# Bfloat16 copies of late weights in HBM, and a new order of the branch groups, in an eight-core decoder block

## The edit

Three things are changed together.

**Copies in HBM.** While groups 2 to 61 of the input projection run, POOL's queue also makes bfloat16 copies of weights, from HBM to HBM: of the three last gates' weights, of all branch weights, and of the first three output groups' weights (`wl`, `wh`). They are 88 copies, each of 1 MB of float32 read and 0.5 MB of bfloat16 written, one and two in turn behind each group's four loads. The groups `gl`, `gh`, `br`, `wl`, `wh` then load their quarters from the copies, without a cast. The 13 groups `wo` still read float32.

**Another order.** `BRANCHES` becomes (0,0..3) and (0,15); then the pairs 4 to 14; then (1,0..3) and (1,15). The gates are made in another order, so that the three last ones are those of (0,0), (0,1), (0,2). These stay in their places and are used there, without a way through HBM.

**Held results and direct tiles.** The five gated results of the first run of groups are stored to `gate_hold` (`held_away`) and come back beside their second gate at the end. With the three gates that stay, this makes 34 stores and 34 loads of 1 MB through `gate_hold`, where 32 and 32 were. The five last merges write their tiles straight into BIG; only chunks 4 to 7 and 8 to 14 are reloaded from `mg_hold`.

```diff
+DIRECT = 5
+SPLIT = list(range(DIRECT - 1)) + [15]
+PAIRED = list(range(DIRECT - 1, 15))
+GATES = ([(0, _m) for _m in range(3, 16)] + [(1, _m) for _m in range(16)] + [(0, 0), (0, 1), (0, 2)])
+BRANCHES = ([(0, _m) for _m in SPLIT] + [(_b, _m) for _m in PAIRED for _b in range(2)] + [(1, _m) for _m in SPLIT])
...
+STAGED = ([("ws", _n, _h) for _n in range(3) for _h in range(4)] + STAGED
+          + [("wos", _n, _h) for _n in range(3) for _h in range(4)])
+STAGE_FROM = 4
+def staged_at(g):
+    return STAGED[3 * (g - STAGE_FROM) // 2:3 * (g + 1 - STAGE_FROM) // 2] if g >= STAGE_FROM else []
...
                 elif kind == "wl":
-                    t.wait_ge(lo_in[m], 32)
+                    if n == 0 and m == M3:
+                        t.wait_ge(m_tiles, 15)
+                    if DIRECT < 9:
+                        t.wait_ge(lo_in[m], 32)
...
             def br_gate(g, n):
-                v.wait_ge(gate_in[n % 4], gate_loaded(n))
+                gate = GATE_USE[n]
+                if n < IN_PLACE:
+                    v.wait_ge(gate_sig, 2 * (29 + n + 1 - FIRST))
+                else:
+                    v.wait_ge(gate_in[gate % 4], place_in(gate))
...
-                if m == 15:
-                    v.wait_ge(pe_prod, NT * NB)
+                if m in SPLIT:
+                    v.wait_ge(gate_in[held % 4], place_in(held))
+                    v.wait_ge(pe_prod, NT * (NA + LAST_ZERO + 1 if m < 15 else NB))
                     def dst(t):
-                        return tile(15, t)
+                        return tile(m, t)
...
+            def held_away(n):
+                dst = gate_d[2 * BRANCHES[n][1]]
+                s.wait_ge(g_mul, 4 * (n + 1))
...
+            for n in range(DIRECT):
+                held_away(n)
+                if n:
+                    s.wait_ge(held_out[(n - 1) % 4], held_stored(n - 1))
+                    place_back(n + 3)
...
                 if kind == "br":
-                    src = wbr_d[n][block_no]
-                elif kind in ("wl", "wh", "wo"):
+                    src = wbs_d[n][block_no]
+                elif kind in ("wl", "wh"):
+                    src = wos_d[n][block_no]
...
+            def stage(name, n, part):
+                if name == "wbs":
+                    dst = wbs_d[n][2 * part:2 * part + 2].rearrange("k (q a) c -> (k q) (a c)", a=2)
+                    src = wbr_d[n][2 * part:2 * part + 2].rearrange("k (q a) c -> (k q) (a c)", a=2)
...
+                p.dma_start(out=dst, in_=src, max_dma_last_dim=8192).then_inc(staged, 16)
...
             for g in range(2, NG):
+                if GROUPS[g] == ("gl", 29):
+                    p.wait_ge(staged, 16 * len(STAGED))
                 for which in RAW_ORDER:
                     weights_in(g, which)
+                for name, n, part in staged_at(g):
+                    stage(name, n, part)
```

More of the change, by code:

```diff
@@ L59, with place_in, merged_at @@
 NA = len(GROUPS)
-GATES = [(_n % 2, _n // 2) for _n in range(32)]
-BRANCHES = ([(0, 0), (0, 1), (1, 0), (1, 1)] + [(_n % 2, _n // 2) for _n in range(4, 28)]
-            + [(0, 14), (0, 15), (1, 14), (1, 15)])
+DIRECT = 5
[3 more added lines that the diff above has]
+BRANCHES = ([(0, _m) for _m in SPLIT] + [(_b, _m) for _m in PAIRED for _b in range(2)] + [(1, _m) for _m in SPLIT])
+MERGED = PAIRED + SPLIT
+LAST_ZERO = BRANCHES.index((0, 14))
+GATE_USE, HELD_USE, PLACE_USER = [], {}, []
+for _n, (_b, _m) in enumerate(BRANCHES):
+    GATE_USE.append(len(PLACE_USER))
+    PLACE_USER.append(("gate", _n))
+    if _b == 1 and _m in SPLIT:
+        HELD_USE[_n] = len(PLACE_USER)
+        PLACE_USER.append(("held", _n))
+    elif _b == 1:
+        HELD_USE[_n] = GATE_USE[_n - 1]
+IN_PLACE = 3
+def place_in(use):
+    loads = len([u for u in range(IN_PLACE, use + 1) if u % 4 == use % 4])
+    return (32 if use % 4 == 3 else 16) * loads
+def merged_at(n):
+    return MERGED.index(BRANCHES[n][1])
 GROUPS += [("br", _n) for _n in range(32)]
@@ L98 @@
 RAW_ORDER = ("22", "21", "12", "11")
+STAGED = ([("wbs", _n, _h) for _n in range(32) for _h in range(2)])
+STAGED = ([("ws", _n, _h) for _n in range(3) for _h in range(4)] + STAGED
[3 more added lines that the diff above has]
+    return STAGED[3 * (g - STAGE_FROM) // 2:3 * (g + 1 - STAGE_FROM) // 2] if g >= STAGE_FROM else []
 def has_halo(g):
@@ L180, in build_program @@
         gate_in = [semaphore(f"gi{i}") for i in range(4)]
+        held_out = [semaphore(f"he{i}") for i in range(4)]
         lo_in = [semaphore(f"lo{i}") for i in range(NT)]
@@ L253, in build_program, with place_quadrant, held_stored @@
         PIECES = [WR[:, (8 + i) * WSLOT + 1024:(9 + i) * WSLOT].bitcast(F32) for i in range(3)] + [PWf[:, 512:1024]]
-        GATE_BUF = [None, WB, WA, PLf]
-        def gate_quadrant(n, th, ch):
-            if n % 4 == 0:
+        PLACES = [WB, WA, PLf, None]
+        def place_quadrant(use, th, ch):
+            if use % 4 == 3:
                 return PIECES[2 * ch + th]
[L259 to L264, removed]
+            return quadrant(PLACES[use % 4], th, ch)
+        def held_stored(use):
+            stores = len([n for n in range(DIRECT) if n <= use and n % 4 == use % 4])
+            return (32 if use % 4 == 3 else 16) * stores
+        XR = [WA, PLf, WB]
         def dest(g, th, ch):
@@ L787, in br_gate @@
                     for ch in range(2):
-                        q = gate_quadrant(n, th, ch)
+                        q = place_quadrant(gate, th, ch)
                         mul(q, q, dest(g, th, ch)).then_inc(g_mul, 1)
@@ L805, in br_gate @@
                     for ch in range(2):
-                        add(dst(RAW_TILE[th, ch]), gate_quadrant(n0, th, ch), gate_quadrant(n, th, ch)).then_inc(m_raw, 1)
-                v.wait_ge(m_raw, 4 * (m + 1))
+                        add(dst(RAW_TILE[th, ch]), place_quadrant(held, th, ch), place_quadrant(gate, th, ch)).then_inc(m_raw, 1)
+                v.wait_ge(m_raw, 4 * (j + 1))
                 tiles_of(dst, m_tiles)
@@ L1000, in residual, with place_back @@
                 s.dma_start(out=XR[n % 3][:, 0:4 * TH], in_=x_d[n]).then_inc(xr_in[n % 3], 16)
-            def gates_back(n):
+            def place_back(use):
+                what, n = PLACE_USER[use]
                 br, m = BRANCHES[n]
-                if n % 4:
-                    s.dma_start(out=GATE_BUF[n % 4][:, 0:4 * TH], in_=gate_d[2 * m + br]).then_inc(gate_in[n % 4], 16)
+                src = gate_d[2 * m + (br if what == "gate" else 0)]
+                if use % 4 < 3:
+                    s.dma_start(out=PLACES[use % 4][:, 0:4 * TH], in_=src).then_inc(gate_in[use % 4], 16)
                     return
-                g4 = gate_d[2 * m + br].rearrange("q (i c) -> q i c", i=4)
-                s.dma_start(out=SHARED3, in_=g4[:, 0:3]).then_inc(gate_in[0], 16)
-                s.dma_start(out=PIECES[3], in_=g4[:, 3]).then_inc(gate_in[0], 16)
+                g4 = src.rearrange("q (i c) -> q i c", i=4)
+                s.dma_start(out=SHARED3, in_=g4[:, 0:3]).then_inc(gate_in[3], 16)
+                s.dma_start(out=PIECES[3], in_=g4[:, 3]).then_inc(gate_in[3], 16)
+            def held_away(n):
+                dst = gate_d[2 * BRANCHES[n][1]]
+                s.wait_ge(g_mul, 4 * (n + 1))
+                if n % 4 < 3:
+                    s.dma_start(out=dst, in_=PLACES[n % 4][:, 0:4 * TH]).then_inc(held_out[n % 4], 16)
+                    return
+                g4 = dst.rearrange("q (i c) -> q i c", i=4)
+                s.dma_start(out=g4[:, 0:3], in_=SHARED3).then_inc(held_out[3], 16)
+                s.dma_start(out=g4[:, 3], in_=PIECES[3]).then_inc(held_out[3], 16)
             def at_group(kind, n):
@@ L1023, in sync_program @@
                     lo_in[m], 16)
[L1024 to L1029, removed]
             for m in range(NT):
@@ new lines, in sync_program, with merged_out @@
+            s.wait_ge(held_out[(DIRECT - 1) % 4], held_stored(DIRECT - 1))
+            place_back(DIRECT + 3)
+            def merged_out(j):
+                m = MERGED[j]
+                s.wait_ge(m_tiles, j + 1)
+                s.dma_start(out=mg_d[:, :, m * TH:(m + 1) * TH].rearrange("t q c -> q t c"), in_=STG3).then_inc(mg_out, 16)
+            for n in range(DIRECT, 32):
+                br, m = BRANCHES[n]
+                j = merged_at(n)
+                if n == LAST_ZERO and DIRECT < 9:
+                    s.wait_ge(mg_out, 16 * (9 - DIRECT))
+                    for t in range(NT):
+                        s.wait_ge(pe_prod, NT * (NA + n) + t + 1)
+                        s.dma_start(out=TILES[:, DIRECT - 1:8, t],
+                                    in_=mg_d[t][:, (DIRECT - 1) * TH:8 * TH].rearrange(
+                                        "q (p c) -> q p c", p=9 - DIRECT)).then_inc(lo_in[t], 16)
+                if br == 0:
+                    continue
+                if n < 30:
+                    s.wait_ge(m_raw, 4 * (j + 1))
+                    for use in sorted((GATE_USE[n], HELD_USE[n])):
```

(13 more changed lines are left out.)

45 lines of the change are left out of this document (20 added, 25 removed).

## What the kernel has to compute

```python
h = rmsnorm(x, norm_w)
proj = h @ w_in                                  # 4096 -> 20480 columns
u_p, z_p, u_c, b_c, c_c, z_c, g_logit = split(proj)
y_pool = causal_multiscale_pool(u_p, pool_w) * pool_scale * silu(z_p)
y_conv = b_c * (causal width-3 conv of c_c * u_c) * silu(z_c)
br = [y_pool @ w_branch[0], y_conv @ w_branch[1]]        # 2048 -> 4096 columns each
gates = sigmoid(g_logit + gate_b)                        # one 4096-wide gate per branch
merged = gates[0] * br[0] + gates[1] * br[1]
out = rmsnorm(x + merged @ w_out, final_norm_w)
```

## Where the time went without the edit

| what | us |
|---|---|
| median of 3 runs | 3066.32 (3064.19 to 3185.64) |
| profiled execution, span of its slowest core (3) | 3050.5 |
| spans of the 8 cores | 3027.2 to 3050.5 |
| TensorE busy | 2816.9 (92%) |
| VectorE busy | 1778.2 (58%) |
| DMA engines, POOL queue / SP queue | 51.2% / 19.7% of the span |

### Its profile

The page is one execution under the profiler, slowest core; times in us unless marked ns, Lnnn a source line. Parts: engine busy times, 40 slices in busy tenths (PEclk is TensorE's granted clock), DMA queues, the critical chain, the costliest instruction groups (busy, mean ns, idle before and its releaser), DMA issues.

```text
span 3050.5 us, 39289 instructions; the slowest of 8 cores (3027.2 to 3050.5 us)
## 1 busy us (share of the span) xinstructions
PE 2816.9 (92%) x14250; PEld 1284.2 (42%) x14250; DVE 1778.2 (58%) x2431; ACT 468.9 (15%) x706; POOL 285.2 (9%) x544
## 2 busy tenths in 40 slices
PE   0899999999999999999999999998699997799990
PEld 0344444444444444444444444443244443344440
DVE  7854555554574557455443343436589995666656
ACT  4301111111101111111111111112011111111110
POOL 0000000000000000000000000011111111000000
PEclk9999999999999999999999999999899998899995
DMA  9556566566656565656666666689999989777749
GB/s 267 76 106 112 87 96 104 89 111 96 100 91 113 89 106 88 112 88 96 115 132 130 128 135 129 131 128 213 247 216 220 216 199 229 184 173 174 180 126 358
DMA packets 157946, 441.51 MB, mean 145 GB/s; under 512 B 12096, under 2 KB 67776, under 8 KB 141120
## 3 DMA queue, kind: packets, MB, share of 16 engines
q0 software_dynamic: 77760, 237.01, 51.2%
q1 hardware_dynamic: 80000, 201.98, 19.7%
HBM read 583.52 MB, written 92.41 MB: 222 GB/s over the span
## 4 chain that ended last, share of the span: by engine, by line
PE 83%; SPq 5%; DMA 5%; DVE 5%; issue 1%; ACT 0%; DVEq 0%; ACTq 0%
PE ps L329 82%; SPq L1022 2%; DMA BIG<-x 1%; SPq L1051 1%; DVE PL L906 1%; DMA mg_hold<-STG 1%; DMA gate_hold<-BIG 1%; PE ps L408 1%; DVE BIG L566 1%; SPq L1058 1%; DVE BIG L959 1%; SPq L1032 1%; DMA BIG<-gate_hold 1%; DMA BIG<-ys_hold 0%; PE ps L324 0%
## 5 line engine op out<-in xcount | busy, mean ns | idle before, releaser
L329 PE MATMUL ps<-BIG,WR 128*128 128x512 bf16 x12320 | 2721.7, 380 | 74.0 <-DMA BIG<-ys_hold 32.2
L329 PEld LDWEIGHTS ps<-BIG,WR 128*128 128x128 bf16 x12320 | 1203.3, 98 | 1546.7 <-issue 109.1
L566 DVE TENSOR_TENSOR WR<-WR 128x2048 bf16<-128x2048 bf16 (+1 forms) x396 | 402.9, 1040 | 47.0 <-PE ps L324 47.0
L566 DVE TENSOR_TENSOR BIG<-ps,SV 128x512 f32<-128x512 f32 x292 | 194.4, 686 | 346.1 <-PE ps L329 327.4
L1102 POOL DMA_DIRECT2D WR<-win x324 | 170.9, 530 | 1824.8 <-PE ps L329 1732.5
L569 DVE TENSOR_TENSOR WR<-WR 128x2048 bf16<-128x2048 bf16 (+1 forms) x264 | 273.8, 1037 | 0.0
L324 PE MATMUL ps<-hh,WR 128*128 128x16 bf16 x1536 | 262.0, 171 | 3.6 <-ACT PL L469 3.6
L534 ACT ACTIVATE SV<-ps 128x512 f32<-128x512 f32 x132 | 78.8, 597 | 1156.1 <-PE ps L329 1048.4
L656 DVE TENSOR_TENSOR SV<-SV,ps 128x512 f32<-128x512 f32 x132 | 90.4, 685 | 277.3 <-ACT SV L558 277.0
L566 DVE TENSOR_TENSOR SV<-ps,SV 128x512 f32<-128x512 f32 x216 | 143.6, 685 | 110.9 <-PE ps L329 103.6
L664 DVE TENSOR_TENSOR SV<-SV,ps 128x512 f32<-128x512 f32 x132 | 90.4, 685 | 189.4 <-PE ps L329 189.4
(11 more groups left out here) (78 smaller groups left out, 739.7 us busy)
## 6 DMA issues: line engine op xcount, KB each, us to landing
WR<-win POOLq DMA_DIRECT2D x300, 512.0 KB, 7.2
WR<-wbr POOLq DMA_DIRECT2D x128, 256.0 KB, 7.4
BIG<-x SPq DMA_DIRECT2D x27, 1024.0 KB, 16.3
gate_hold<-BIG SPq DMA_DIRECT2D x26, 1024.0 KB, 4.0
WR<-wo POOLq DMA_DIRECT2D x52, 512.0 KB, 8.2
BIG<-gate_hold SPq DMA_DIRECT2D x16, 1024.0 KB, 13.0
ys_hold<-STG SPq DMA_DIRECT2D x16, 896.0 KB, 19.8
BIG<-ys_hold SPq DMA_DIRECT2D x14, 1024.0 KB, 20.7
```

Source lines behind the costliest of these rows:

```text
L329: ins = t.matmul(bank(g, name)[:, 0:TH], w[:, k * 128:(k + 1) * 128], operand(g, m, k), start=fresh and k == 0, stop=k == K - 1, skip_grou ...
L566: return v.tensor_tensor(out=out, in0=in0, in1=in1, op=ALU.add)
```

## On the chip

The kernel now needs 2.9% less time.

| | us |
|---|---|
| changed kernel, two of four executions | 2978.16 and 2980.74 |
| kernel before, three of four executions on the same chip | 3064.19 to 3068.66 |
| ratio (95% interval) | 0.9713 (0.9692 to 0.9734) |
| profiled execution of the changed kernel | 2980.74, span of its slowest core (1) 2979.2 |

The change makes the kernel faster by 2.9%. 2992 was predicted.

What follows compares the result with a forecast made beforehand. TensorE was taken to run gapless at full clock where fed, losing 89.4 us in two late dips. Span 3050.5 - 89.4 + 7.0 + 3 + 2 + 3 = 2976, plus 15.8, gave 2992 us; range 2976 to 3040.

Steps and rivals of the forecast that it cites:

- The dips: TensorE's two late stretches, 2105.6 to 2240 and 2500 to 2680 us, losing 44.2 and 44.4; 89.4 us lost in all.
- The 2 and 3 us left in the two dips: Loss expected to remain after the change: 2 us in the first dip, 3 us in the second.
- bfloat16 loads: In the branch pairs, weights read without cast cost 2.87 us per MB, not 6.26, saving 3.6 of every 12.09 us.
- The rival of a fixed price: bfloat16 does not make a weight quarter cheaper, so only the order helps: 3012 us, chance 0.08.
- The copies: 88 HBM copies at 3.5 us of DMA time each, 308 us in all, hidden in free time before 1680 us.
- The free 559 us: DMA time unused by both queues in the stretch up to 1680 us, enough for copies up to 6.35 us each.
- The store of branch inputs: Copies delay this store by up to 7.0 us; four such places cost about a microsecond each, 3 us put.
- The run of merges: Six merges in a row at the end, VectorE rounds of 13.87 us: TensorE waits 7.0 us in all.
- Late double loads: Third rival: the last five groups' paired loads push the first direct merges 5 us back, 3005 to 3020 us, chance 0.14.
- the second rival: bfloat16 quarters are no cheaper, their engine time being a fixed price; only the order helps: 3012 us, chance 0.08.
- The sum of 2976: Forecast span in us: 3050.5 - 89.4 + 7.0 + 3 + 2 + 3.
- The 15.8 us on top: Added to the forecast span to reach the time, because the median stood 15.8 us above the profiled span.

Runs made afterwards that it cites:

- first series: The changed kernel's first timing on one chip: 2978.16 and 2980.74 us in undisturbed executions, ratio 0.9713 to the kernel before.
- The order alone: Against the changed kernel: new order, held results and direct tiles kept, but no copies, every quarter read from float32; 3045.64 us in one execution.
- second series: The changed kernel again, unchanged, on another chip: 2973.39 to 2975.06 us, ratio 0.9729 to the kernel before.

## Looking back

### Why the prediction was right, and where it was not

- **The dips.** 89.4 us to win was right: the last matmul ends 7.6 and 14.9 us above the end without loss. The 2 and 3 us left in the two dips were too cautious. Neither trace has any wait for BIG.
- **bfloat16 loads.** The mechanism was right, the term mis-sized: 3.51 and 3.16 us per MB landed where 2.87 was put, so a half group's quarters save 2.9 to 3.3 of 12.09 us, not 3.6. It was enough. The rival of a fixed price is refuted: a quarter of 0.262 MB costs 0.8 to 0.9 us of engine time, and 1.6 in float32. By the fixed 2.0 us of the Trainium skill (DMA: Bandwidth & Descriptors, "Anatomy of one DMA — SWDGE (gpsimd) path"), taken as engine time, it could not be under 2.0. The same section of the Trainium skill puts most of the 2.0 us down to completion latency, and the trace agrees with that reading.
- **The copies.** 3.5 us was too low: 4.35 to 5.2, between that and the value of 5.5 for reading and writing end to end. The free 559 us, from which the 6.35 us a copy came, agree with the runs: one set is free, two cost 207 us. The quarters land in 9.1 us, as forecast (about 10), and the DMA share is 0.88 (0.83 was said).
- **The store of branch inputs.** Right in kind: VectorE waits for it four times, 56.2 us in all, and in the kernel before not once. TensorE loses 1.46 us at one of four places in one series and nothing in the other, where 3 us were put. At that place VectorE wrote STG at 274.00, not 265.75; that the 1.46 us follow from it is argued, since the trace names no releaser for them:

```profile
274.00 2.73 DVE L771 SCALAR_TENSOR_TENSOR STG<-ps,prm_sb,BIG 128x512 bf16<-128x512 f32 x4 [18.17 <-DMA ys_hold<-STG]
```

- **The run of merges.** 1.6, 1.8, 1.8 and 1.8 us were forecast, 7.0 in all. Where no gate is late, the waits are 1.63, 1.63, 1.73 and 1.52 behind a first 0.76 that was not forecast. From the first of these starts on, the groups begin 13.88, 13.87, 13.98 and 13.76 us apart, together 7.1 us more than four times 12.09. So the mechanism and the pace, read from one round of before, were right, and one wait was missed.
- **Late double loads.** The third rival, with 0.14, came true in part: 5.0 us of VectorE's time and 3.6 us of lower clock on the first series' slowest core, none in the second, so a few us instead of 13 to 28.
- **The order alone** was expected at 3012 in the second rival and measured at 3046. The step that failed is the assumption that only the two named waits would stay: the store of merged tiles behind two gate loads, the residual and the gates behind the reloads were not looked for with the float32 price. In the changed kernel that store still lands in 18.2 us, but VectorE does not wait for it.
- **From span to time.** The sum of 2976 lies between the spans of 2971.8 and 2979.2. The 15.8 us on top were wrong, and are why 2992 is too high: the term set the median of three runs against the span of another execution. Every profiled execution here whose time is known took 1.5 to 2.0 us more than its own slowest span (2980.74 and 2979.2; 3187.53 and 3186.0). The rest was the kernel's spread between executions: the kernel before alone goes from 3049.66 to 3069.3 on the chip of the second series.
- **The sum of the span was in part lucky.** It put 15 us on top of 2961.1: 5 in the dips, 7 for the merges, 3 at the stores. The first series has 14.9 up to the last matmul, but of other parts: nothing in the dips, 1.46 at a store, and the rest from the merges, the late gates and the clock. Behind the last matmul it has 3.2 more (84.9 us to the end, 81.7 before), for which there was no term. In the second series it is 7.6 and 3.1.

The time lies in the range of 2976 to 3040 on the first chip and 1 to 3 us below it on the second, where the kernel before was also faster.

### What to carry to other kernels

Where a reload and a casting stream share the DMA engines, price the stretch in engine time per MB and queue, by what is read: a stretch with spare engine time earlier may pay for a cheaper stream later, up to a price that can be worked out. A new order moves every store and load relative to its neighbours in the queue, so what lands behind what is to be read from the order for each of them, not only for the waits that one hopes to remove. Set a sum made on a span against the time of that same execution.

### What the runs showed of the hardware

A copy from HBM to HBM with a cast from 1 MB of float32 to 0.5 MB of bfloat16 takes 4.35 to 5.2 us of the 16 engines and lands in 14.0 us (the branch weights). A load costs 3.1 to 3.3 us of them per MB read with a cast from float32, and 3.16 to 3.51 as bfloat16 without one. The same store of 0.92 MB lands in 8.3 us in the kernel before, 11.2 ahead of two loads in its queue and 21.1 behind them. The same seven loads take 22 us to issue on SP beside bfloat16 weights, and 45 to 57 beside float32 ones. And the same kernel can have its last gates late on five cores of eight in one execution and on none in another, on another chip.
